# Gate logits of an attention projection: weights stationary, tokens moving, and the result turned back a stage later

## The edit

The gate chunk is computed as two tiles of 512 tokens: the 48 weight columns are the stationary operand, and 512 tokens (four tiles of the held turned tokens) move. The accumulator then holds 48 rows (gates) by 512 columns (tokens). ScalarE copies that, and it is stored to a new array `gateT` of 48 x 1024. The compression stage loads `gateT` whole, TensorE turns it back by eight transposes between the first and the second layer of the compression, and ScalarE's sigmoid reads the transposes' result.

```diff
 def project_stage(..., gateT=None):
-    N = NC * TT
+    turned = gateT is not None
+    N = (NC - 1) * TT + 2 if turned else NC * TT
...
             def store(n):
-                    sp.dma_start(natural[2][t * P:(t + 1) * P, :], nat[:, i % RT, 0:natural[1]]).then_inc(nat_out[i % RT], 16)
+                    if turned and n // TT == NC - 1:
+                        sp.dma_start(gateT[:, t * BANK:(t + 1) * BANK], nat[0:natural[1], i % RT, :]).then_inc(nat_out[i % RT], 16)
+                    else:
+                        sp.dma_start(natural[2][t * P:(t + 1) * P, :], nat[:, i % RT, 0:natural[1]]).then_inc(nat_out[i % RT], 16)
...
             def matmuls(n):
+                    if turned and c == NC - 1:
+                        s_hi, s_lo = (y[:, t * (TT // 2):(t + 1) * (TT // 2), k, :] for y in hT)
+                        to = acc[0:cols, n % 4, :].rearrange("p (t c) -> p t c", c=P)
+                        nc.tensor.matmul(to, r_hi, s_hi, start=k == 0, stop=False)
+                        nc.tensor.matmul(to, r_hi, s_lo, start=False, stop=False)
+                        ins = nc.tensor.matmul(to, r_lo, s_hi, start=False, stop=k == KD - 1)
+                        continue
                     nc.tensor.matmul(acc[:, n % 4, 0:cols], x_hi, r_hi, start=k == 0, stop=False)
...
             def take_acc(n):
+                    if turned and n // TT == NC - 1:
+                        nc.scalar.activation(nat[0:natural[1], i % RT, :], acc[0:natural[1], n % 4, :], ACT.Copy).then_inc(nat_done, 1)
+                        return
...
 def compress_select_stage(...):
-        g_raw = st.sb("g_raw", [P, TT, 3 * C_HEADS])
+        g_raw = st.sb("g_raw", [3 * C_HEADS, SEQ])
...
-            sp.dma_start(g_raw[:], gate_cols.rearrange("(t p) n -> p t n", p=P)).then_inc(g_in, 16)
+            sp.dma_start(g_raw[:], gateT).then_inc(g_in, 16)
...
                 ins.then_inc(hid_ready, 1)
+            te.wait_ge(g_in, 16)
+            for t in range(TT):
+                ins = nc.tensor.transpose(ps_t[:, 1, t * 3 * C_HEADS:(t + 1) * 3 * C_HEADS], g_raw[:, t * P:(t + 1) * P],
+                                          ident[0:3 * C_HEADS, 0:3 * C_HEADS])
+            ins.then_inc(g_turned, 1)
             te.wait_ge(w2_in, 16)
...
             def transposes(i):
                 te.wait_ge(pn_done, i + 1)
+                if i == 0:
+                    te.wait_ge(norm, 4)
...
-            act.wait_ge(g_in, 16)
-            nc.scalar.activation(gates[:], g_raw[:], ACT.Sigmoid).then_inc(norm, 1)
+            act.wait_ge(g_turned, 1)
+            nc.scalar.activation(gates[:], ps_t[:, 1, 0:TT * 3 * C_HEADS].rearrange("p (t n) -> p t n", n=3 * C_HEADS), ACT.Sigmoid)\
+                .then_inc(norm, 1)
```

More of the change, by code:

```diff
@@ L937, in _, with project_stage @@
             heads(dve, prepare, chunk, lambda it, x: None)
-def project_stage(nc, name, x_sb, gain, w, chunks, ident, x=None, rows=None):
+def project_stage(nc, name, x_sb, gain, w, chunks, ident, x=None, rows=None, gateT=None):
     LP, LC = 32, SEQ // 32
@@ L1921, in _, with compress_select_stage @@
             rounds(dve, body)
-def compress_select_stage(nc, kvT, pe, w1, w2, k_gain, gate_cols, qT, gates, selT, mixed, ident, slopes):
+def compress_select_stage(nc, kvT, pe, w1, w2, k_gain, gateT, qT, gates, selT, mixed, ident, slopes):
     G, J = KV_HEADS, GROUP
@@ L1977, in compress_select_stage @@
                                 "norm", "ktok_done", "ktr_ready"))
-        zeroed, kcp_done, vcp_done, slopes_set, dist_done, bias_step, bias_done, alive_set, force_set, both_set, blocks_set = (
-            st.sem(x) for x in ("zeroed", "kcp_done", "vcp_done", "slopes_set", "dist_done", "bias_step", "bias_done",
+        g_turned, zeroed, kcp_done, vcp_done, slopes_set, dist_done, bias_step, bias_done, alive_set, force_set, both_set, blocks_set = (
+            st.sem(x) for x in ("g_turned", "zeroed", "kcp_done", "vcp_done", "slopes_set", "dist_done", "bias_step", "bias_done",
                                 "alive_set", "force_set", "both_set", "blocks_set"))
@@ L2316, in trunk @@
     proj1 = dram("proj1", (SEQ, ODD_IN))
+    gateT = dram("gateT", (3 * C_HEADS, SEQ))
     q1T = dram("q1T", (C_HEADS, HA, SEQ))
@@ L2374, in trunk @@
             (DM, BANK, None, (0, 2 * KV_HEADS, None, 1.0, kvT, None)), queries(0), queries(1), keys_values(0), keys_values(1),
-            (main, 3 * C_HEADS, (0, 3 * C_HEADS, proj1[:, main:ODD_IN], ACT.Copy), None)], ident)
+            (main, 3 * C_HEADS, (0, 3 * C_HEADS, None, ACT.Copy), None)], ident, gateT=gateT)
         with ExitStack() as c:
@@ L2380, in trunk @@
                 compress_select_stage(nc, kvT, nsa_cmp_pe[0, :, :, :], nsa_cmp_w1[0, :, :, :], nsa_cmp_w2[0, :, :, :],
-                                      nsa_k_gain[0, 0, :], proj1[:, main:ODD_IN], q1T, gates, selT, mixed, ident,
+                                      nsa_k_gain[0, 0, :], gateT, q1T, gates, selT, mixed, ident,
                                       slopes(C_HEADS, 0, C_HEADS))
```

## What the kernel has to compute

```python
h = rms_norm(x, attn_norm[layer])
proj = h @ w_in                                   # 1024 x 2608
q, kc, vc, ks, vs, kw, vw, g = jnp.split(proj, [D_MODEL + C_KV_WIDTH * i for i in range(7)], axis=-1)
...
gates = jax.nn.sigmoid(g.astype(f32)).reshape(Bn, S, 3, C_KV_HEADS, C_GROUP).transpose(2, 0, 3, 4, 1)[..., None]
...
o = gates[0] * o_cmp + gates[1] * o_slc + gates[2] * o_win
```

## Baseline

| what | before |
|---|---|
| time, median of 3 runs | 3524.17 us (3521.8 to 3530.64) |
| profiled execution, span | 3521.2 us |
| TensorE busy in the span | 3176.7 us (90%) |
| VectorE, ScalarE busy | 1549.7 us (44%), 1181.0 us (34%) |
| mean granted clock of TensorE | 0.943 |
| granted clock, 1934 to 1936 us | 1.00, 20 matmuls |
| granted clock, 1936 to 1938 us | 0.63, 14 matmuls |
| granted clock, 1938 to 1940 us | 0.50, 11 matmuls |
| last copy of a gate tile out of the accumulator | at 1969.50 us |
| DMA, 1990 to 2010 us | 204 GB/s |

### Profiler output for the unedited kernel

The page is one execution under the profiler, slowest core; times in us unless marked ns, Lnnn a source line. Parts: engine busy times, 40 slices in busy tenths (PEclk is TensorE's granted clock), DMA queues, the critical chain, the costliest instruction groups (busy, mean ns, idle before and its releaser), DMA issues. The chain is left out here.

```text
span 3521.2 us, 43297 instructions
## 1 busy us (share of the span) xinstructions
PE 3176.7 (90%) x15498; PEld 2614.6 (74%) x15498; DVE 1549.7 (44%) x3375; ACT 1181.0 (34%) x2349; POOL 64.8 (2%) x111
## 2 busy tenths in 40 slices
PE   8998576888899999999899757998998899999999
PEld 6887576666688888888788555776777788888887
DVE  3132766565323132323543066887885323132323
ACT  5232332453212121212443064665663212121211
POOL 0000000000000000000000140000000000000000
PEclk9999687999999999999999677999999999999999
DMA  4343101322112122211363602211201112121212
GB/s 144 107 107 102 34 25 43 65 64 78 42 48 90 42 72 60 69 57 48 87 173 102 127 19 53 65 33 33 64 2 54 42 48 90 42 75 57 79 48 96
DMA packets 266161, 236.79 MB, mean 67 GB/s; under 512 B 44296, under 2 KB 206088, under 8 KB 265960
## 3 DMA queue, kind: packets, MB, share of 16 engines
q1 hardware_dynamic: 265960, 234.18, 23.9%
HBM read 188.80 MB, written 45.15 MB: 66 GB/s over the span
## 5 line engine op out<-in xcount | busy, mean ns | idle before, releaser
L442 PE MATMUL ffn_acc<-m_hi,ffn_w_hi 128*128 128x512 f32 x1408 | 438.5, 392 | 18.8 <-DVE ffn_w_lo L523 18.8
L442 PE MATMUL ffn_acc<-m_lo,ffn_w_hi 128*128 128x512 f32 x1408 | 439.2, 393 | 0.0
L442 PE MATMUL ffn_acc<-m_hi,ffn_w_lo 128*128 128x512 f32 x1408 | 438.0, 392 | 0.0
L523 DVE TENSOR_TENSOR ffn_w_lo<-ffn_raw,ffn_w_hi 128x1024 fp32r<-128x1024 f32 x88 | 107.8, 1225 | 747.7 <-ACT ffn_w_hi L482 747.7
L482 ACT ACTIVATE ffn_w_hi<-ffn_raw 128x1024 fp32r<-128x1024 f32 x88 | 93.3, 1060 | 760.3 <-PE ffn_acc L442 747.2
L1120 PE MATMUL in_acc<-in_w_hi,in_hT_hi 128*128 128x512 f32 (+1 forms) x832 | 330.7, 398 | 0.0
L1122 PE MATMUL in_acc<-in_w_hi,in_hT_lo 128*128 128x512 f32 (+1 forms) x832 | 324.9, 391 | 0.0
L1121 PE MATMUL in_acc<-in_w_lo,in_hT_hi 128*128 128x512 f32 (+1 forms) x832 | 324.4, 390 | 0.0
L442 PEld LDWEIGHTS ffn_acc<-m_hi,ffn_w_hi 128*128 128x128 f32 x1408 | 265.4, 189 | 78.2 <-DVE ffn_w_lo L523 19.6
L442 PEld LDWEIGHTS ffn_acc<-m_hi,ffn_w_lo 128*128 128x128 f32 x1408 | 265.1, 188 | 59.5
L442 PEld LDWEIGHTS ffn_acc<-m_lo,ffn_w_hi 128*128 128x128 f32 x1408 | 265.3, 188 | 58.4
(11 more groups left out here) (296 smaller groups left out, 5285.9 us busy)
## 6 DMA issues: line engine op xcount, KB each, us to landing
ffn_d_raw<-in_ffn_w_down SPq DMA_DIRECT2D x176, 256.0 KB, 2.8
ffn_raw<-in_ffn_w_gate SPq DMA_DIRECT2D x44, 512.0 KB
ffn_raw<-in_ffn_w_up SPq DMA_DIRECT2D x44, 512.0 KB
in_raw<-in_hy_w_in SPq DMA_DIRECT2D x56, 256.0 KB
proj<-in_nat SPq DMA_DIRECT2D x40, 256.0 KB
in_raw<-in_nsa_w_in SPq DMA_DIRECT2D x40, 256.0 KB
at_qa<-at_turned SPq DMA_DIRECT2D x320, 0.5 KB
at_qa<-q1T_hi SPq DMA_DIRECT2D x16, 264.0 KB
```

The lines of the kernel that those rows point to most:

```text
L442: ins = nc.tensor.matmul(acc[:, m, half, :].rearrange("p (t c) -> p t c", c=P), w[:, m, k, :], h[:, half * S:(half + 1) * S, k, :], start= ...
```

## On the chip

Run time went down by 0.82%.

The changed kernel takes 3499.02 us (median of 4 runs, 3493.08 to 3503.51), against 3522.99 us for the kernel before (4 runs, 3519.61 to 3530.64): 24.0 us less by the medians. The ratio is 0.9918, with a 95% interval of 0.9890 to 0.9946, which is 19 to 39 us. The profiled execution took 3495.04 us, with a span of 3493.3 us.

What follows compares the result with a forecast made beforehand. The prediction took TensorE to be the limit in the gate chunk. Saving 26.6 us there, less 0.8 us for turning back, takes 25.8 us off 3524.2: 3498.4 us, range 3493 to 3506.

Steps and rivals of the forecast that it cites:

- The main cause: Last chunk of the second input projection: TensorE is the limit, busy 37.46 of 37.5 us, at granted clock 0.56.
- The size of the new chunk: Gate chunk: 48 matmuls of 512 moving columns at 0.226 us take 10.9 us instead of 37.5, saving 26.6 us.
- The end of the stage: After the gate chunk: last copy and store stay about as long; key tile's work needs little more than 5.4 us.
- The turning back: Compression stage: eight transposes of about 0.11 us each, partly hidden behind ScalarE's activations, cost 0.8 us.
- The sum: Whole kernel: 26.6 saved less 0.8 gives 25.8 us off 3524.2, so 3498.4 us.
- The way to the other side: Gate chunk: at a quarter of full-width rate, 43.2 plus 0.8 replaces 37.5 us, kernel 3530.7 us; chance of slower 0.02.

## Looking back

### Why the prediction was right

**The main cause.** The gate chunk was bound by TensorE, at the end of a stage where the other engines were nearly idle (ScalarE 4.04 us busy of 37.5, VectorE 2.06), and the change made it 25.8 us shorter: 37.09 us from the first matmul's start to the last's before, 11.29 after. Two things were paid for in the old form, and both are gone. The first is the clock. Moving only 48 columns behind each 128-wide load, TensorE's granted clock fell from 1.00 (2.4 GHz) to 0.50 (1.2 GHz) about 4.5 us into the chunk, although the profile shows the engine busy all the time, and the matmuls went from one every 0.11 us to one every 0.21. The timeline of the kernel before shows the fall:

```profile
1936.12 0.27 PE L1122 MATMUL in_acc<-in_w_hi,in_hT_lo 128*128 128x48 f32 x1
1936.23 0.27 PE L1120 MATMUL in_acc<-in_w_hi,in_hT_hi 128*128 128x48 f32 x1
...
1936.86 0.39 PE L1121 MATMUL in_acc<-in_w_lo,in_hT_hi 128*128 128x48 f32 x1
1937.07 0.39 PE L1122 MATMUL in_acc<-in_w_hi,in_hT_lo 128*128 128x48 f32 x1
```

With the old form kept and 256 columns moved instead of 48, the clock stayed at 1.00, the chunk took 23.22 us, and the kernel was 14 us faster (8 to 20; ratio 0.9959) while it did more work. So 13.9 us of the 25.8, at least, are the clock's (at least, because 256 columns cost 0.01 us a matmul more than 48 at the same clock). The second is the weight load: with tokens stationary, all 128 columns of every token tile are loaded for the sake of 48 moving ones, 0.11 us a matmul at full clock. With 48-wide weights stationary and 128 tokens moving, still 192 matmuls, one costs 0.06 us and the chunk takes 12.00 us. That is 11.2 us less than with 256 columns moving. Since that run's wider stream has a share in these 11.2, the load's part is better taken from the old form's own pace at full clock: 192 x 0.111 = 21.3 us is an estimate of its chunk without the fall, and then the load is worth about 9.3 us and the clock about 15.8. Merging the 192 matmuls into 48 adds only 0.7.

The Trainium skill, "TensorE: Matmul & The Clock Gate", section "Back-to-back issue gap", says that in a stream of load and matmul pairs the spacing is set by both operations. The trace agrees: 48 columns behind a 128-wide load start 0.11 us apart and 256 columns 0.12, but 128 columns behind a 48-wide load 0.06. The Trainium skill, same page, section "HAM oscillation — how this bites in real kernels", tells of a clock that is lost when TensorE waits for a DMA between its groups of matmuls. Here there was no such wait, for TensorE was busy for 37.46 of the 37.5 us, and its clock fell all the same.

**The size of the new chunk.** The prediction had 48 matmuls at the full-width pace of 0.226 us, 10.9 us, at the clock of the chunks before. The clock was 1.00, and the pace 0.23 us: 11.6 us with the last key tile's transposes in it. Right to 0.7 us. That the clock would be 1.00 was taken over from the chunks before without a reason, and it held; how much of the old chunk's 37.5 us was the clock's and how much the load's the prediction left open.

**The end of the stage.** The prediction held that the last copy and store stay about as long as they were, and that the key tile's stores need little more than the matmuls that they overlap. The second is so: in the changed kernel their issue ends at 1939.6 us, 1.4 us before the last gate copy begins at 1941.0. The first was off by 1.15 us: from the last matmul's start to the next stage's first load it is 3.36 us before and 4.51 after. The copy takes 0.59 us instead of 0.21 (48 partitions by 512 values, not 128 by 48), and from its end to that load, over the store, it is 3.48 us instead of 2.72; the store carries 96 KB, not 24.

**The turning back.** The prediction counted 0.8 us, with eight transposes of 0.11 us each, partly hidden behind ScalarE. The eight take 0.70 us, and all but 0.3 us is hidden: from the end of the compression's first layer to the first score matmul it is 7.96 us with the eight transposes, against 7.68 us in the kernel before and 7.69 us in the changed kernel with the transposes left out. The gain goes through to the end: TensorE waits for the same loads in the next stage (idle for 16.49 us ahead of the compression before, 16.50 after), and these now start sooner.

**The sum.** Predicted 26.6 less 0.8, 25.8 us; by the traces 24.65 less 0.3, about 24.4 us; by the medians 24.0 us, to 3499.0 where 3498.4 was predicted. The terms erred by under 1.5 us each, and the errors went in both directions. That the two times agree to 0.6 us is in part luck: the prediction counted from 3524.2 us, while the kernel before, with a fourth execution, has a median of 3523.0, and single executions of the changed kernel lie up to 10 us apart.

**The way to the other side.** A slower kernel would have needed a quarter of the full-width rate, with 48-wide weights and a moving operand gathered from four token tiles. The 512 gathered columns started 0.23 us apart, so neither cost anything that shows beyond 0.01 us a matmul.

### What to carry to other kernels

In a product with one narrow side, make the narrow side stationary and the long side move: the load is then short (0.06 us a matmul here, where the long side as the stationary one took 0.11 at the same clock). Look for a tail chunk whose granted clock falls while TensorE is busy without a gap; there each matmul cost nearly twice its time at full clock, and even moving useless columns paid (14 us here). A transpose that the new layout asks for is nearly free where TensorE would wait for another engine's activation anyway: of 0.70 us, 0.3 came through here.

### What the runs showed of the hardware

A busy TensorE can lose its clock: it fell from 1.00 to 0.50 in a stretch without a gap, and did not come back in the 32 us to the chunk's end. Why it fell is not shown beyond this: the same loads with 256 moving columns kept it at 1.00, and no width between was run. The busy times of the kernel before, the gate chunk up to the fall and after it (columns as for the other windows):

```profile
1932.00:1936.00 4.00, 4.00 (x39) 4.00 (x37) 1.64 (x6) 2.67 (x9) 0.00 (x0) 1.00 0.18 55
1937.00:1969.00 32.00, 32.00 (x152) 32.00 (x151) 0.00 (x0) 1.26 (x6) 0.00 (x0) 0.50 0.08 21
```

The weight load slows with the clock: the pace with 128-wide loads and 48 columns was 0.11 us at 1.00 and 0.21 us at 0.50, and one load's row lasts 192 ns in the first of these windows and 333 ns in the second.

Behind a 128-wide load 208 further moving columns cost 0.01 us a matmul (0.111 to 0.120 us).

Executions differ ahead of the change too: the gate chunk began at 1929.27, 1930.88, 1931.98, 1934.82 and 1938.25 us in the profiled executions of the five kernels, which are the same up to there. What spreads them was not traced. A change of 25 us is better measured from a point just ahead of it than by two spans.
